# Inverse roots of two kinds of norms by Newton steps on VectorE in place of Ln and Exp on ScalarE

## What was changed

The norms before the feed-forward part and the last norm ("ffn" and "fin") take the path by steps; the norm before the mixer and those of the latents keep Ln and Exp. ScalarE now only moves mean + eps out of PSUM. VectorE then makes a first guess from the bits of the float (one operation) and two Newton steps of three operations each. Each operation waits for the one before it. The seven are put ahead of the eight chunks in the same background lane, with costs of 300 and 6 times 520 ns in the plan. The result has one buffer (`root`) with one scratch buffer (`half`) in place of two alternating ones. The scratch of the software descriptor ring is set to 8192 bytes.

```diff
+RSQRT_BITS = float(0x5F1FFFF9)
+RSQRT_STEPS = ((1.68191391, 0.703952253), (1.5, 0.5))
...
+def by_steps(norm):
+    return norm[0] != "mix"
...
-        return [(520.0, lambda c=c: p.add("chunk", norm, c)) for c in range(KC)]
+        out = [(520.0, lambda c=c: p.add("chunk", norm, c)) for c in range(KC)]
+        if by_steps(norm):
+            out = [(w_, lambda i=i: p.add("root", norm, i)) for i, w_ in enumerate([300.0] + 6 * [520.0])] + out
+        return out
...
-    nc = bass.Bass("TRN2", target_bir_lowering=False)
+    nc = bass.Bass("TRN2", target_bir_lowering=False, dynamic_dma_scratch_size=8192)
...
+        root, half_step = sbt("root", [128, BLK], F32), sbt("half", [128, BLK], F32)
...
-                    evict(rstd[b][:], bank_ap(*stage)[:, :BLK], AF.Ln, stage, scale=1.0 / D, bias=EPS)
-                    act.wait_ge(*empty(*stage))
-                    engine.activation(out=rstd[b][:], in_=rstd[b][:], func=AF.Exp, scale=-0.5).then_inc(s_rstd, 1)
+                    if by_steps(norm):
+                        evict(rstd[b][:], bank_ap(*stage)[:, :BLK], AF.Identity, stage, scale=1.0 / D, bias=EPS)
+                    else:
+                        evict(rstd[b][:], bank_ap(*stage)[:, :BLK], AF.Ln, stage, scale=1.0 / D, bias=EPS)
+                        act.wait_ge(*empty(*stage))
+                        engine.activation(out=rstd[b][:], in_=rstd[b][:], func=AF.Exp, scale=-0.5).then_inc(s_rstd, 1)
...
+                elif kind == "root":
+                    norm, i = x
+                    mean = rstd[norm[3] % 2]
+                    a_, b_ = RSQRT_STEPS[(i - 1) // 3]
+                    if i:
+                        dve.wait_ge(s_root, nth[stage] - 1)
+                    else:
+                        dve.wait_ge(*empty("sum", norm))
+                        dve.wait_ge(s_chunk, CHUNKS_BEFORE[stage])
+                    if i == 0:
+                        step = engine.tensor_scalar(out=root[:].bitcast(I32), in0=mean[:].bitcast(I32), scalar1=-0.5,
+                                                    scalar2=RSQRT_BITS, op0=ALU.mult, op1=ALU.add)
+                    elif i % 3 == 1:
+                        step = engine.scalar_tensor_tensor(out=half_step[:], in0=root[:], scalar=-b_, in1=mean[:],
+                                                           op0=ALU.mult, op1=ALU.mult)
+                    elif i % 3 == 2:
+                        step = engine.tensor_tensor(out=half_step[:], in0=half_step[:], in1=root[:], op=ALU.mult)
+                    else:
+                        step = engine.scalar_tensor_tensor(out=root[:], in0=half_step[:], scalar=a_, in1=root[:],
+                                                           op0=ALU.add, op1=ALU.mult)
+                    step.then_inc(s_root, 1)
...
-                    dve.wait_ge(s_rstd, nth["sum", norm])
+                    if by_steps(norm):
+                        dve.wait_ge(s_root, nth["root", norm, 6])
+                    else:
+                        dve.wait_ge(s_rstd, RSTD_NO[norm])
...
+                    factor = root if by_steps(norm) else rstd[b]
```

More of the change, by code:

```diff
@@ L9 @@
 BF16 = mybir.dt.bfloat16
+I32 = mybir.dt.int32
 AF = mybir.ActivationFunctionType
@@ L762, in build_program @@
         s_init, s_kr, s_rc, s_causal = sem("init"), sem("kr"), sem("rc"), sem("causal")
+        s_root = sem("root")
         s_square, s_rstd, s_chunk = sem("square"), sem("rstd"), sem("chunk")
@@ L840, in build_program @@
         LATS = [stage[1] for stage in p.steps if stage[0] == "z" and stage[2] == 0]
+        RSTD_NO, CHUNKS_BEFORE, chunks, rstds = {}, {}, 0, 0
+        for stage in p.steps:
+            chunks += stage[0] == "chunk"
+            if stage[0] == "sum" and not by_steps(stage[1]):
+                rstds += 1
+                RSTD_NO[stage[1]] = rstds
+            if stage[0] == "root":
+                CHUNKS_BEFORE[stage] = chunks
         UPS = [stage for stage in p.steps if stage[0] == "up"]
@@ L1237, in _ @@
                     g = {"mix": SM_GMIX, "ffn": SM_GFFN, "fin": SM_GFIN}[which]
-                    dve.wait_ge(s_rstd, nth["sum", norm])
+                    if by_steps(norm):
+                        dve.wait_ge(s_root, nth["root", norm, 6])
+                    else:
+                        dve.wait_ge(s_rstd, RSTD_NO[norm])
                     dve.wait_ge(d_smalls, 16)
-                    engine.scalar_tensor_tensor(out=dst[:, b, c, :], in0=h[:, b, c, :], scalar=sm(l, g + c), in1=rstd[b][:],
+                    factor = root if by_steps(norm) else rstd[b]
+                    engine.scalar_tensor_tensor(out=dst[:, b, c, :], in0=h[:, b, c, :], scalar=sm(l, g + c), in1=factor[:],
                                                 op0=ALU.mult, op1=ALU.mult).then_inc(s_chunk, 1)
```

## The program it belongs to

```python
def rmsnorm(x, g):
    xf = x.astype(jnp.float32)
    y = xf * lax.rsqrt(jnp.mean(xf * xf, axis=-1, keepdims=True) + NORM_EPS)
    return (y * g.astype(jnp.float32)).astype(x.dtype)

def hybrid_layer(h, ...):
    hn = rmsnorm(h, g_mix)
    z = hn @ w_in                      # pool, latents of q and kv, k_rope, two gates
    a = pool_mixer(u, pool_w, pool_scale)
    b = mla_attention(...)             # q and kv latents have norms of their own
    merged = jax.nn.sigmoid(gate_a) * (a @ w_pa) + jax.nn.sigmoid(gate_b) * (b @ w_pb)
    h = h + merged @ w_o
    hn = rmsnorm(h, g_ffn)
    return h + (jax.nn.silu(hn @ w_gate) * (hn @ w_up)) @ w_down

def reference(...):
    h = concatenate([meta, x])
    for i in range(2):
        h = hybrid_layer(h, ...)
    return rmsnorm(h, final_norm_g)[:, 16:]
```

## Where the time went without the edit

| | before |
|---|---|
| time, median of 3 runs | 4709.43 us (4698.73 to 5118.17) |
| profiled execution: its own time | 4705.88 us |
| profiled execution: span of the slowest core | 4704.2 us |
| TensorE matmuls busy | 4387.9 us (93%) |
| ScalarE busy | 2312.8 us (49%) |
| VectorE busy | 2177.1 us (46%) |
| GpSimd busy | 559.3 us (12%) |
| granted TensorE clock, mean | 0.976 of full speed |
| TensorE's share of the chain that ended last | 82% |
| VectorE's and ScalarE's shares of it | 7% and 4% |

### One profiled run, no edit

The page is one execution under the profiler, slowest core; times in us unless marked ns, Lnnn a source line. Parts: engine busy times, 40 slices in busy tenths (PEclk is TensorE's granted clock), DMA queues, the critical chain, the costliest instruction groups (busy, mean ns, idle before and its releaser), DMA issues.

```text
span 4704.2 us, 108511 instructions; the slowest of 8 cores (4685.3 to 4704.2 us)
## 1 busy us (share of the span) xinstructions
PE 4387.9 (93%) x37800; PEld 2881.4 (61%) x37800; DVE 2177.1 (46%) x4532; ACT 2312.8 (49%) x5031; POOL 559.3 (12%) x1479
## 2 busy tenths in 40 slices
PE   4788899999999989999999999999999999999998
PEld 2455566666666656666666666666666666666665
DVE  3767544444444344354354444434435434444443
ACT  4787754554554455465455465455445543222221
POOL 0121111111111111111111111111111110000000
PEclk7899999999999999999999999999999999999999
DMA  6221344654555555565564454555455456686675
GB/s 158 71 55 35 78 91 94 146 108 87 135 99 94 111 122 99 99 139 97 101 139 90 94 133 85 106 107 128 88 99 126 85 99 151 115 159 126 132 139 102
DMA packets 153448, 508.37 MB, mean 108 GB/s; under 512 B 16480, under 2 KB 94432, under 8 KB 127200
## 3 DMA queue, kind: packets, MB, share of 16 engines
q0 software_dynamic: 56496, 348.45, 42.8%
q1 hardware_dynamic: 96432, 152.99, 10.1%
HBM read 782.31 MB, written 67.50 MB: 181 GB/s over the span
## 4 chain that ended last, share of the span: by engine, by line
PE 82%; DVE 7%; issue 5%; ACT 4%; DMA 2%; POOL 0%; DVEq 0%; SPq 0%; ACTq 0%; POOLq 0%
PE ps L851 75%; PE ps L930 4%; ACT sb_pt L1023 1%; DVE sb_qh L1184 1%; DMA sb_h<-xT 1%; DVE sb_nx L1240 1%; DMA sb_bx<-bS 1%; PE ps L924 1%; ACT L1023 1%; DVE sb_hn L1240 1%; DVE sb_sg L1372 1%; PE ps L886 1%; DVE sb_qh L1183 1%; PE ps L900 1%; PE ps L944 0%
## 5 line engine op out<-in xcount | busy, mean ns | idle before, releaser
L851 PE MATMUL ps<-sb_hn,sb_wb 128*128 128x344 bf16 x12288 | 2001.8, 311 | 81.2 <-DVE sb_sg L1372 63.0
L1023 ACT ACTIVATE sb_pt<-ps 128x512 bf16<-128x512 f32 (+4 forms) x2624 | 1291.7, 533 | 847.5 <-PE ps L851 822.3
L851 PEld LDWEIGHTS ps<-sb_hn,sb_wb 128*128 128x128 bf16 x12288 | 1192.1, 98 | 706.4 <-issue 111.5
L851 PE MATMUL ps<-sb_act,sb_wb 128*128 128x344 bf16 x6528 | 1034.4, 310 | 10.1 <-DVE sb_act L1340 4.2
L851 PE MATMUL ps<-sb_qh,sb_kh 128*128 128x512 bf16 (+3 forms) x2560 | 856.5, 351 | 13.2 <-ACT sb_pt L1023 11.0
L851 PEld LDWEIGHTS ps<-sb_act,sb_wb 128*128 128x128 bf16 x6528 | 634.1, 98 | 332.1 <-issue 14.4
L930 PEld LDWEIGHTS ps<-sb_vh,sb_pt 128*128 128x128 bf16 x8704 | 547.6, 98 | 247.6 <-issue 31.1
L930 PE MATMUL ps<-sb_vh,sb_pt 128*128 128x65 bf16 x8704 | 671.7, 194 | 9.9 <-POOL sb_pt L1394 4.4
L1394 POOL TENSOR_SCALAR_AFFINE_SELECT sb_pt<-sb_pt 128x128 bf16<-128x128 bf16 (+1 forms) x1088 | 350.7, 331 | 2225.3 <-ACT sb_pt L1023 2214.8
L1149 ACT ACTIVATE sb_sg<-ps 128x344 f32<-128x344 f32 x528 | 241.5, 457 | 602.0 <-PE ps L851 601.7
L1372 DVE SCALAR_TENSOR_TENSOR sb_sg<-sb_sg,ps 128x344 f32<-128x344 f32 x528 | 269.7, 511 | 567.2 <-ACT sb_sg L1149 565.4
(11 more groups left out here) (79 smaller groups left out, 2648.8 us busy)
## 6 DMA issues: line engine op xcount, KB each, us to landing
sb_wb<-wst POOLq DMA_DIRECT2D x176, 1024.0 KB, 8.9
sb_wb<-wst POOLq DMA_DIRECT2D x96, 896.0 KB, 8.1
sb_wb<-wst POOLq DMA_DIRECT2D x96, 704.0 KB, 6.9
sb_h<-xT SPq DMA_DIRECT2D x20, 1376.0 KB, 7.8
nS<-sb_nx SPq DMA_DIRECT2D x24, 688.0 KB, 3.8
sb_hn<-nS SPq DMA_DIRECT2D x24, 688.0 KB, 5.5
sb_bx<-bS SPq DMA_DIRECT2D x24, 688.0 KB, 12.3
hS<-sb_h SPq DMA_DIRECT2D x12, 1376.0 KB, 9.8
```

The source lines that it names most:

```text
L851: mm = engine.matmul(out, lhsT, rhs, start=i == 0, stop=i == len(pairs) - 1)
L1023: engine.activation(out=out, in_=ps, func=func, **kw).then_inc(emptied[p.bank[stage][0]], 1)
```

## Timing with the edit

The kernel now needs 1.5% more time.

The changed kernel is slower: the ratio to the kernel before is 1.0152, with a 95% interval of 1.01 to 1.0204, or some 70 us (the interval leaves open whether the loss is over 2%). The profiled execution took 4774.01 us (4705.88 before), and its slowest core a span of 4772.5 us (4704.2).

What follows compares the result with a forecast made beforehand. TensorE was taken as busy 93% of the span, so changes on ScalarE or VectorE count only where it waits. The terms -50 - 10 + 48 + 6 gave -6 us: 4704 us, range 4672 to 4742.

Steps and rivals of the forecast that it cites:

- the table loads: Around feed-forward and closing norms, about 59 loads go, 76 us of ScalarE; TensorE gets back 50 us, perhaps 10 more.
- the roots: Seven dependent VectorE operations per norm, 3.9 us; they add 48 us over twelve feed-forward stages and 6 at the kernel's end.
- feed-forward starts: At the start of each feed-forward stage, new waiting of about 2.5 us (first block) and 1.5 (second): 48 us over twelve.
- the allowance for the starts beside attention: In feed-forward stages beside attention, the first block's new wait is less than 2.5 us, as attention hides some; no size given.
- The tail: At the kernel's end no TensorE work hides anything: two roots add 7.8 us, a table load and an Exp go; 6 more.
- The ring: The smaller descriptor ring costs nothing if two weight loads still fit in it, as they are issued about 9 us apart.
- The way to the slower side that was named: Ring holds little over one weight load; 368 loads delayed 0.4 us each, 4850 us; slower by over 2% had chance 0.04.

## Afterwards

### Why the prediction was wrong

The prediction was 4704 us, about no change, from -60 us for the table loads and +54 for the roots (the seven VectorE operations that make one inverse root). The kernel became 1.5% slower, some 70 us. The signs of both sides held, and so did the counts; both sizes missed, in the same direction.

**The main cause.** VectorE works in the plan's order, and there the seven operations of each inverse root stand ahead of the chunks and the pooling steps that TensorE waits for. Both cost: the operations take VectorE's time, and their charge (the time that the plan reckons for them) moves the chunks and pooling steps behind evictions that wait for TensorE. With the roots left out of the changed kernel its middle part (from the first merge of the gates to the last update of `h`) took 4076.2 us in place of 4177.6, and the tail behind it 14.8 in place of 23.9: they cost 110.5 us. Of the 101.4 in the middle, 52.4 appear with the steps' places in the plan alone and no instruction behind them, 13.6 more with the operations on 16 of the 344 columns, and 35.4 more with their full width. This split holds for the plan's own placement: charged with nothing in the plan and put in a row, the same operations cost 163 us at full width (4239.3 - 4076.2), since the evictions then wait.

**The gain: table loads.** Expected: 59 loads of 1.28 us go, and TensorE gets back 50 us of its 63.0 us of waits for the gate product, and 10 elsewhere. The count was exact (14 loads left of 73). Worth were 41 us, the time of the kernel before less that of the changed kernel without its roots. The failed step is to put nearly all of the wait for the gate product down to table loads: without loads and without roots, 46.3 us of it stay, so 17 went. The Trainium skill, "ScalarE: Activation LUTs", section "What ACT_TABLE_LOAD costs", gives about 1283 ns for the load and about 1380 ns more for a drain. The trace agrees on the load (1283 ns, mean of 72) and has no such drain beside it: before the change an operation ended at 4532.82 us, the load behind it ran from 4532.84 to 4534.12, and the Ln began at 4534.13.

**The cost: feed-forward starts.** Expected: a root of 3.9 us, and 48 us of new waits over twelve starts, 2.5 us for the first block and 1.5 for the second. A root is 4.0 us with its gaps, so that term held. The 48 are twelve times the full 4.0; the allowance for the starts beside attention was named but is not in the sum. Against the changed kernel without its roots, the twelve starts take 85.5 us more: 12.6 each without attention (37.9 / 3) and 5.3 beside it (47.6 / 9). The failed step is the mis-sized wait: it counted only part of the root's own time, and put what the steps push back, and the clock, at nothing. In the last start the first block's wait went from 1.26 to 5.48 us; with the places kept and no operation it was already 3.43, so the order made about half of the rise. The second block got a wait of 2.76 us on the chunks.

**The clock was left out.** The prediction had no term for it. After those two waits the granted clock was 0.50 for a few microseconds, and eight matmuls took 2.45 us in place of 1.33; after the 1.26 us wait of before it stayed at 1.00. The changed kernel has 24 starts without attention (three on each of eight cores); in 21 of them the records show 10.2 us at 0.50, and before the change or without the roots, on the cores of the table, none. What this costs shows with the places kept and no operations: the same start, with the same waits of 3.43 and 2.14 us, took 36.3 us where the clock stayed at 1.00 and 40.7 where 10.2 us of it were at 0.50. So of the 12.6 us that the roots cost such a start (32.4 us without them, 45.1 with), about 3.9 are the order, 4.4 the clock and 4.4 the operations. Over the middle part, TensorE's busy time at 0.50, halved, is 58 us after, 32 without roots, 50 with the places alone and 48 before (medians of the cores), so the clock makes about 26 us of the roots' cost, 18 of the 52 that the order costs, and 16 of what the missing table loads gave back. The Trainium skill, "TensorE: Matmul & The Clock Gate", section "What's actually happening", says that the half rate is the default state and that activity releases it. The records fit: at the last start the clock fell during the wait of 5.48 us and was back at 1.00 from 4588.4 us on, with TensorE at work since the wait ended at 4583.81.

**The turns were left out.** The norm at the end of a span was taken as free except at the very end. Its lane is served ahead of the pooling lane while attention runs, so three pooling steps came late at each of two steps to the next span in the second layer, with waits of 3.6 to 4.3 us. These two steps took 95.0 us, and 80.6 without the roots: 14.4 us, all of it from the place, as it is there without any operation too (95.3).

**The tail.** Expected: 6 us more. It took 23.9 us in place of 16.7, that is 7.2. This term held.

**The ring.** Expected: no cost as long as two weight loads fit. The kernel before with only the ring made smaller took 1.0015 times its time (0.9964 to 1.0065), with every piece as before. The way to the slower side that was named was this one; the real one was the term already in the sum, at double its size.

What stays open: why the clock fell on some cores and not on others after the same waits, and whether a quarter of the mean in place of the inverse root, which gives TensorE other numbers to multiply, changed the clock by itself in the kernels that used it. The parts of the clock over the whole middle are read from records and not from a run that held the clock fixed.

### What to carry to other kernels

An engine that is 46% busy on average can be full exactly where the bottleneck waits for it. Before moving work there, count in the timeline of that one stretch what the engine must do between the event that releases the work and the one that needs it. When a step is charged in a software plan, ask which steps it pushes back, here cheap chunks and pooling steps behind evictions that wait for the bottleneck. And a wait of TensorE of several microseconds can bring matmuls at half clock behind it, here 4.4 us for a start that waited 5.6.

### What the runs showed that was not expected

- An order of steps can cost as much as the steps: with the charged places and no instruction in them, the kernel lost 52.4 us against the one without.
- Seven dependent operations in one row on VectorE were worse than the same seven spread between evictions: 4239.3 us against 4177.6 in the middle part, though the chunks then stood as early in the order as before the change.
- Cutting 344 columns to 16 brought an operation from 0.51 to 0.175 us, to a third and not to a twentieth, with the same gap of 0.10 us between dependent ones. Seven of them still take about 1.9 us.
- After waits of 5.48 and 2.76 us the granted clock was 0.50; after one of 1.26 us it was 1.00. But after waits of 3.43 and 2.14 us in one and the same kernel it was 0.50 on one core and 1.00 on another, and the stretch took 4.4 us more.
